# Two transformer-like blocks of two layers on one core: residual stream kept by token, second matrices with stationary activations

**Profiler page.** One profiled execution on the slowest core, in us unless ns is written; L12 is line 12 of the kernel. 1 busy time (PEld: TensorE's weight loads), 2 busy tenths in 40 slices (PEclk: granted clock), 3 DMA queues, 4 the chain that ended last, 5 costly groups with the idle time before them and its releaser, 6 DMA issues. The chain is left out here.

```text
span 3136.3 us, 48084 instructions
## 1 busy us (share of the span) xinstructions
PE 2693.7 (86%) x20302; PEld 2568.4 (82%) x20302; DVE 1417.2 (45%) x2109; ACT 1411.2 (45%) x1977; POOL 960.4 (31%) x438
## 2 busy tenths in 40 slices
PE   7988879978889999888799788897877897877997
PEld 7988769967889999888699588897765897855987
DVE  3335545664343233364454733332343664353663
ACT  4446434534344344463355343443443663433662
POOL 3433212412334334333124133342211333301332
PEclk9999889988989999998899799998877898866998
DMA  5544301613445555441026044454311454411453
GB/s 178 183 148 135 94 1 48 182 41 105 164 141 182 177 161 182 135 142 54 1 88 182 1 148 161 149 182 147 103 56 54 131 166 150 113 44 54 148 162 108
DMA packets 337218, 376.36 MB, mean 120 GB/s; under 512 B 24934, under 2 KB 281836, under 8 KB 337004
## 3 DMA queue, kind: packets, MB, share of 16 engines
q1 hardware_dynamic: 335296, 371.21, 38.1%
q10 hardware_dynamic: 1708, 2.08, 0.2%
HBM read 372.14 MB, written 1.06 MB: 119 GB/s over the span
## 5 line engine op out<-in xcount | busy, mean ns | idle before, releaser
L377 PE MATMUL psum<-x_split,w_hi 128*128 128x256 f32 x5640 | 1624.4, 288 | 115.6 <-DVE x_split L1434 59.9
L378 PE MATMUL psum<-x_split,w_hi 128*128 128x256 f32 x5640 | 1614.1, 286 | 0.0
L379 PE MATMUL psum<-x_split,w_lo 128*128 128x256 f32 x5640 | 1612.8, 286 | 0.0
L225 POOL TENSOR_TENSOR w_lo<-raw,w_hi 128x1024 fp32r<-128x1024 f32 x354 | 863.2, 2440 | 1702.6 <-ACT w_hi L203 1702.5
L377 PEld LDWEIGHTS psum<-x_split,w_hi 128*128 128x128 f32 x5640 | 1101.1, 195 | 134.7 <-DVE x_split L1434 67.1
L378 PEld LDWEIGHTS psum<-x_split,w_hi 128*128 128x128 f32 x5640 | 1101.6, 195 | 0.3
L379 PEld LDWEIGHTS psum<-x_split,w_lo 128*128 128x128 f32 x5640 | 1100.8, 195 | 0.0
L203 ACT CAST w_hi<-raw 128x1024 fp32r<-128x1024 f32 x708 | 734.3, 1045 | 480.7 <-PE psum L379 454.0
L213 DVE TENSOR_TENSOR w_lo<-raw,w_hi 128x1024 fp32r<-128x1024 f32 x354 | 500.1, 1413 | 780.0 <-ACT w_hi L203 780.0
L1448 DVE SCALAR_TENSOR_TENSOR act<-pad,pv,act 128x256 f32<-128x256 f32 x288 | 159.6, 619 | 85.9 <-ACT act L960 85.9
L975 ACT CAST x_split<-hid 128x512 fp32r<-128x512 f32 x66 | 41.0, 620 | 186.0 <-DVE hid L1478 186.0
(11 more groups left out here) (287 smaller groups left out, 2416.8 us busy)
## 6 DMA issues: line engine op xcount, KB each, us to landing
raw<-in_w_in SPq DMA_DIRECT2D x448, 256.0 KB, 3.0
raw<-in_ffn_w_in SPq DMA_DIRECT2D x352, 256.0 KB, 3.1
raw<-in_ffn_w_out SPq DMA_DIRECT2D x176, 256.0 KB, 2.9
raw<-in_w_up SPq DMA_DIRECT2D x176, 256.0 KB, 3.0
raw<-in_w_down SPq DMA_DIRECT2D x88, 256.0 KB, 3.0
raw<-in_ssm_w_branch SPq DMA_DIRECT2D x64, 256.0 KB, 3.0
raw<-in_dn_w_branch SPq DMA_DIRECT2D x32, 256.0 KB, 2.9
raw<-in_w_out SPq DMA_DIRECT2D x32, 256.0 KB, 3.2
```

Of the source, the lines that this page charges most:

```text
L225: self.nc.gpsimd.tensor_tensor(self.lo[b % SPL][:, :], self.raw[b % RAW][:, :], self.hi[b % SPL][:, :].bitcast(F32), ALU.subtract).then_in ...
L377: nc.tensor.matmul(out, hi, xh, start=first, stop=False, skip_group_check=True)
L378: nc.tensor.matmul(out, hi, xl, start=False, stop=False, skip_group_check=True)
L379: return nc.tensor.matmul(out, lo, xh, start=False, stop=final, skip_group_check=True)
```

**Old kernel.**

| what | us |
|---|---|
| median of 3 runs | 3137.85 (3137.12 to 3138.45) |
| profiled execution | 3137.83 |
| its span | 3136.3 |
| PE busy in the span | 2693.7 (86%) |
| VectorE, ScalarE, GpSimd busy | 1417.2, 1411.2, 960.4 |
| mean granted clock | 0.90 |

**Reference program.**

```python
def rms_norm(x, w):
    xf = x.astype(jnp.float32)
    y = xf * lax.rsqrt(jnp.mean(xf * xf, axis=-1, keepdims=True) + EPS)
    return (y * w.astype(jnp.float32)).astype(x.dtype)
...
        h = h + 0.5 * swiglu(rms_norm(h, ffn1_norm[l]), ffn1_w_in[l], ffn1_w_out[l])
        u = rms_norm(h, mix_norm[l])
...
        merged = (jax.nn.sigmoid(gate_s) * (y_s @ ssm_w_branch[l])
                  + jax.nn.sigmoid(gate_d) * (y_d @ dn_w_branch[l]))
        h = h + merged @ w_out[l]
        h = h + 0.5 * swiglu(rms_norm(h, ffn2_norm[l]), ffn2_w_in[l], ffn2_w_out[l])
    return rms_norm(h, final_norm)
...
        h = rms_norm_2(x, ln_mix_pre[l])
        x = x + rms_norm_2(hybrid_mixer(h, rel_bias, ...), ln_mix_post[l])
        h = rms_norm_2(x, ln_ffn_pre[l])
        x = x + rms_norm_2(conv_ffn(h, w_up[l], conv_w[l], conv_b[l], w_down[l]), ln_ffn_post[l])
```

**Modification.**

`h` now lies by token: 128 tokens on the partitions, two tiles t, 1024 features in a row; the input is loaded straight into it and the output stored straight from it in four pieces. The product of a second matrix, of the gate columns and of the output matrices is turned round: 128 tokens of the activations are stationary, and 512 columns of the weights move (`pe_by_token`). The last block marks each quarter (token tile, half of the features) as it ends (`rows_made`), and its readers wait for the quarter. The gates and the delta branch's and output matrices use banks 0 to 3.

A norm squares by token with the sum over features taken by the same activation (`act_square`). The inverse root of 128x2 elements is multiplied into a diagonal on VectorE, and PE turns and scales a chunk with it, two plain fp32 matmuls of 128x128 per chunk; ScalarE and VectorE take high and low part out of PSUM, 128x256 each, with the gain. Four chunks are turned ahead, the other four between the matmuls of the first unit, each of whose chunks waits for its own low part. A post norm reads the result where it lies in PSUM; its gain and the final norm's are copied to all partitions by DMA (`spread_row`), the post gains on ScalarE's queue ahead of each second mixer, which waits for them. The sum before the output matrix is turned back by 16 transposes.

```diff
-def pe_rows(k, x, first, final):
+def pe_by_token(k, banks, x, hi, lo, first, final):
+
+    for t, bank in enumerate(banks):
+        xh, xl = k.xh(x)[:, tile(t)], k.xl(x)[:, tile(t)]
+        nc = k.nc
+        nc.tensor.matmul(bank, xh, hi, start=first, stop=False, skip_group_check=True)
+        nc.tensor.matmul(bank, xh, lo, start=False, stop=False, skip_group_check=True)
+        yield nc.tensor.matmul(bank, xl, hi, start=False, stop=final, skip_group_check=True)
+
+
+def pe_rows(k, x, base, first, final, *event):
+
 
     b, hi, lo = k.pe_block()
-    for t in range(8):
-        out = k.bank(4 + t // 2)[:, (t % 2) * S:(t % 2) * S + S]
-        cols = slice(t * P, t * P + P)
-        ins = pe_split_mm(k.nc, out, hi[:, cols], lo[:, cols], k.xh(x), k.xl(x), first and t % 2 == 0, final)
+    for half in range(2):
+        cols = slice(half * 512, half * 512 + 512)
+        banks = [k.bank(base + 2 * t + half) for t in range(2)]
+        for t, ins in enumerate(pe_by_token(k, banks, x, hi[:, cols], lo[:, cols], first, final)):
+            if final and (t, half) != (1, 1):
+                ins.then_inc(*k.x_pe.up(*event, "rows", t, half))
     ins.then_inc(*k.w_used.up(b))
...
+def pe_turn(k, s, l, c):
+
+    for t in range(2):
+        if c == 0:
+            k.nc.tensor.wait_ge(*k.x_dve.at(s, l, "diag", t))
+        ins = k.nc.tensor.matmul(k.turned(c)[:, tile(t)], k.h[:, t, tile(c)], k.diag[:, t, :], start=True, stop=True,
+                                 skip_group_check=True)
+    ins.then_inc(*k.x_pe.up(s, l, "turned", c))
...
+def pe_next(k, s, l):
+
+    def ready(kc):
+        k.nc.tensor.wait_ge(*k.x_dve.at(s, l, "x_lo", kc))
+        if kc < 4:
+            pe_turn(k, s, l, kc + 4)
+    return ready
...
-    nc.tensor.wait_ge(*k.x_dve.at("mix", l, "gated_s", 3))
+        pe_rows(k, 8 + kc, 4, kc == 0, kc == SI // P - 1, "ssm_w", l)
+    nc.tensor.wait_ge(*k.x_act.at("gate", l, "read", 3, 1))
...
+def act_square(k, src, t, half, event):
+
+    k.nc.scalar.activation(k.token(k.by_token(), t, half), src, FN.Square,
+                           accum_out=k.sq_sums[:, 2 * half + t:2 * half + t + 1]).then_inc(*event)
...
+def act_turned(k, s, l, gain, after):
+
+
+    nc = k.nc
+    for t in range(2):
+        for half in range(2):
+            nc.scalar.wait_ge(*after(t, half))
+            act_square(k, k.token(k.h, t, half), t, half, k.x_act.up(s, l, "sq", t, half))
+    act_inv_root(k, s, l)
+    for c in range(ND):
+        nc.scalar.wait_ge(*k.x_pe.at(s, l, "turned", c))
+        nc.scalar.activation(k.xh(c), k.turned(c), FN.Identity, scale=gain(c)).then_inc(*k.x_act.up(s, l, "x_hi", c))
...
+        for n in range(2):
+            nc.scalar.dma_start(k.post_gain[:, n, :], spread_row(io["post_gains"], 2 * l + n)).then_inc(
+                *k.par_landed.up("post", l, n))
+        nc.scalar.wait_ge(*k.par_landed.at("post", l, 1))
...
+def dve_turned(k, s, l, gain):
+
+    nc = k.nc
+    dve_sq_sums(k, s, l)
+    nc.vector.wait_ge(*k.x_act.at(s, l, "rs"))
+    for t in range(2):
+        nc.vector.tensor_scalar(k.diag[:, t, :], k.ident(), k.rs_t[:, t:t + 1], None, ALU.mult).then_inc(
+            *k.x_dve.up(s, l, "diag", t))
+    for c in range(ND):
+        nc.vector.wait_ge(*k.x_act.at(s, l, "x_hi", c))
+        nc.vector.scalar_tensor_tensor(k.xl(c), k.turned(c), gain(c), k.xh(c).bitcast(F32), ALU.mult,
+                                       ALU.subtract).then_inc(*k.x_dve.up(s, l, "x_lo", c))
```

More of the change, by code:

```diff
@@ L483, in pe_mixer1 @@
     nc = k.nc
[L484 to L488, removed]
+    pe_norm(k, "mix", l)
+    blocks = [pe_unit_half(k, k.bank(0), half, pe_next(k, "mix", l)) for half in range(2)]
+    for half, (b, hi, lo, _) in enumerate(blocks):
         pe_small_extra(k, half, hi, lo).then_inc(*k.w_used.up(b))
@@ L505, in pe_mixer1 @@
     nc.tensor.wait_ge(*k.sm_dve.at(l, SG - 1, 1, "y"))
-    pe_project(k, "gate", l, 8, lambda u: [read("gate", u - 4)] if u >= 4 else [])
+    for u in range(4):
+        for t in range(2):
+            if u >= 2:
+                nc.tensor.wait_ge(*k.x_act.at("gate", l, "read", u - 2, t))
+        for kc in range(ND):
+            if kc % 2 == 0:
+                b, hi, lo = k.pe_block()
+            cols = slice(kc % 2 * 512, kc % 2 * 512 + 512)
+            banks = [k.bank(2 * (u % 2) + t) for t in range(2)]
+            for ins in pe_by_token(k, banks, kc, hi[:, cols], lo[:, cols], kc == 0, kc == ND - 1):
+                pass
+            if kc % 2:
+                ins.then_inc(*k.w_used.up(b))
     nc.tensor.wait_ge(*k.sm_act.at(l, SG - 1, "rs"))
@@ L896, in pe_program @@
     nc = k.nc
-    token = flat(k.tmp[:, :, :]).rearrange("p (t d) -> p t d", t=2)
     nc.tensor.wait_ge(*k.landed.at("con1"))
+    for t in range(2):
+        nc.tensor.wait_ge(*k.x_landed.at(t))
     nc.tensor.wait_ge(*k.memset.at("eps"))
[L900 to L904, removed]
     for l in range(L):
@@ L908, in pe_program @@
         pe_ffn(k, "ffn2", l)
-    nc.tensor.wait_ge(*k.x_dve.at("final", 0, "squares"))
-    pe_sum(k, k.bank(7), 2, "final", 0, "sum")
     pe_bias(k)
@@ L1127, in act_mixer1 @@
     act_ssm(k, l)
-    act_units(k, "gate", l, 8, FN.Sigmoid, k.gates, 0)
-    act_read(k, "gate", l, 7, FN.Sigmoid, k.gates)
+    for u in range(5):
+        for q in range(4 if u < 4 else 0):
+            k.act_hi()
+        if u:
+            nc.scalar.wait_ge(*k.used("gate", l, 4 * u))
+            for t in range(2):
+                nc.scalar.activation(k.token(k.gates, t, u - 1), k.bank(2 * ((u - 1) % 2) + t), FN.Sigmoid).then_inc(
+                    *k.x_act.up("gate", l, "read", u - 1, t))
     for _ in range(SI // P + DH):
@@ L1591, in dve_mixer1 @@
         k.dve_lo()
-    nc.vector.wait_ge(*k.used("ssm_w", l, SI // P))
-    nc.vector.wait_ge(*k.x_act.at("gate", l, "read", 7))
-    for b in range(4):
-        nc.vector.tensor_tensor(flat(k.tmp[:, 2 * b:2 * b + 2, :]), k.bank(4 + b), flat(k.gates[:, 2 * b:2 * b + 2, :]),
-                                ALU.mult).then_inc(*k.x_dve.up("mix", l, "gated_s", b))
+    nc.vector.wait_ge(*k.x_act.at("gate", l, "read", 1, 1))
+    y, gates = k.by_token(), (lambda t, half: k.token(k.gates, t, half))
@@ new lines, in dve_mixer1 @@
+    for half in range(2):
+        for t in range(2):
+            g = gates(t, 2 + half)
+            nc.vector.wait_ge(*rows_made(k, "dn_w", l, "dn_w", DH, t, half))
+            nc.vector.tensor_tensor(g, k.bank(2 * t + half), g, ALU.mult).then_inc(
+                *k.x_dve.up("mix", l, "gated_d", t, half))
+            nc.vector.wait_ge(*k.x_dve.at("mix", l, "gated_d", t, half))
+            nc.vector.tensor_tensor(k.token(y, t, half), k.token(y, t, half), g, ALU.add).then_inc(
+                *k.x_dve.up("mix", l, "merged", t, half))
```

319 lines of the change are left out of this document (170 added, 149 removed).

**Predicted.** PE was taken to bound the kernel, busy 86% of the span, mostly with fp32r 128x256 matmuls, and standing between the matrices around norms. Terms: 55.6 + 5.2 + 51.6 = 112 us, so 3138 - 112.4 = 3025 us, range 2996 to 3068.

**Effect.** Faster: a run takes 3.3% less time than it did.

The changed kernel takes 3032.27 us in the median of four runs (3029.52 to 3036.2), the kernel before 3137.48 (3135.67 to 3138.45): the ratio is 0.9666, with an interval of 0.965 to 0.9683, 105 us less. The forecast was 3025, with a range of 2996 to 3068. The profiled execution is the shortest of the four (3029.52, span 3028.0), so its span is compared with that of before, 3136.3: 108.3 us less. PE's busy time fell by 40 us only, its instructions by 2668; its share rose from 86% to 88%, so most of what went was time in which PE stood still.

What follows compares the result with a forecast made beforehand.

Steps and rivals of the forecast that it cites:

- A: Turned matrices, 244 blocks: 512-wide matmuls start 0.22 us apart, a block takes 2.64 instead of 2.88 us; 55.6 us gained.
- B: First mixer's end: PE no longer waits 2.58 us for the gated product before the delta branch's matrix; 5.2 us gained.
- C: Norms, start and end: earlier adds, squares by token, turning by PE, direct stores; 51.6 us gained in all.
- Nearest is plain fp32: Turned matrices: plain fp32 128x256, two cycles a column and 0.22 us apart, taken as the new matmul's price.
- at 512 the load has room: Turned matrices: loading a stationary tile takes 0.11 us beside the stream, as long as the stream at 256 columns.
- by columns: Rival, turned matrices: 512 columns cost 0.24 us, A gains nothing, B and C remain, 57 us; 3081 us, 10%.
- two cycles a column: Rival (slower), turned matrices: wide moving weights lose the one-pass rate, 0.44 instead of 0.22 us; about 3670 us, 3%.
- the far faster stream: Rival, turned matrices: wide matmuls well over a column a cycle, PE outruns the feed, A 239 us; about 2840 us, 3%.
- the feed: Rival, turned matrices: weights come at no more than 186 GB/s, a block takes 2.82 us, A falls to 15; about 3066, 8%.
- I take nothing: Second stop, in front of the output matrix: keeps DVE's length, gains some overlap, gets 16 transposes; no gain counted.
- the same: Norm before layer 1's second mixer: gain as at the conv norm, 8.3 us, less the copied gains' load; 4 us left.
- norms barely shorter: Rival, norms: PE turns at half clock, each hop costs half a microsecond more, ten norms lose some 25 us; about 3050, 8%.

Runs made afterwards that it cites:

- the ones: Changed kernel plus plain fp32 matmuls of ones in PE's stop ahead of each turn, into a bank nobody reads: 3013.81 us, ratio 0.9609.
- the run that lacks one of them: Changed kernel, but every reader of a turned matrix's result waits for the end of its last block instead of its quarter: 3062.48 us, ratio 0.975.
- the later load: Changed kernel with post gains loaded after the second mixer's pre-norm and layer 1's parameters ahead of the last post norm: 3015.01 us, ratio 0.9611.
- the single runs above: Changed kernel with 64 of 128 tokens stationary, 3035.22 us; PE's gated-product wait restored, 3028.25; that plus products waiting for the whole SSM matrix, 3050.21.

**Why the prediction was right, and where it was not.**

The time was 7 us from the forecast, the sign and size were right. But the parts were off by more, and in both directions. The table sets the prediction's terms beside the profiled spans; each place is the difference of the distance between two PE stops in the two timelines, less 0.159 us (2.880 less 2.721) for each turned block in it. So A counts every block as if it ran at the full clock, and what the half clock takes away stands in the other rows.

| part | predicted | measured |
|---|---|---|
| A: 244 blocks | 55.6 | 38.7 |
| B: end of the first mixer, two layers | 5.2 | 11.5 |
| C: plain norms, five | 12.6 | 16.5 |
| C: post norm with conv norm, two | 16.6 | 14.5 |
| C: norm before layer 1's second mixer | 4 | 6.6 |
| C: ahead of layer 0's second mixer | 2 | 3.9 |
| C: start | 2 | 3.0 |
| C: end | 14.4 | 14.7 |
| attention, which the change leaves alone | 0 | -2.7 |
| first mixers' other stages, output matrix of the second | 0 | 1.6 |
| sum | 112.4 | 108.3 |

**A, mis-sized by 17 us.** The step that failed is "Nearest is plain fp32", with its reason that "at 512 the load has room": I took 0.22 from plain fp32, whose two cycles a column leave next to nothing beyond 213 ns (0.216 between two starts behind the first), and put 0.227 (35 us) as a bound "if the 0.013 ... comes once per matmul". It does: the rows of the same type at the full clock, 0.120 against 0.107, were the nearer ones. The Trainium skill, TensorE: Matmul & The Clock Gate, section Wait — 56ns, not 53.3ns?, knows a fixed cost per matmul that shows only at the full clock. The kind agrees with this case: 0.43 for 512 columns at half clock is 512 cycles of 1.2 GHz with nothing to see beyond them. Its size, 2.5 ns, doesn't agree for fp32r, where it is 13; it does for plain fp32 (0.216). The rivals by columns (0.24), two cycles a column (0.44) and the far faster stream (the 131 ns) are all out by the distance of 0.227. So is the feed: a stretch of the change (same columns as above), all but its first 2 us inside a second matrix, goes at 193 GB/s with PE without a gap, above the 186 I had as the most (the kernel before itself has 189 from 743 to 833 us):

```profile
1000.00:1060.00 60.00, 60.00 (x275) 50.04 (x274) 14.86 (x13) 23.03 (x23) 26.31 (x11) 1.00 0.58 193
```

One sign named for A failed: the last second matrix was to take 58 instead of 63 us, but it took 62.0 after 64.9: the starts are 0.227 and not 0.22 apart, and in both kernels its first blocks wait for low parts (see C).

**B, less than half of what came.** "The wait is 2.58 us ... 5.2" held, and so did its cause. "I take nothing" for the second stop did not: the products and sums by quarter and the 16 transposes between them bring the first output matmul 1.26 us closer to the last delta matmul (4.65 instead of 5.91), and PE, which works in between, keeps the full clock (1.00 from 841.6 to 863.6), while the kernel before had 0.91 from 862.2 to 887.6, behind its stop of 5.63 us.

**C, right in its places, low by 7.6 us.** Turns were to begin about 6 us after the last add starts; it is 5.5. The third block was to come 0.8 late at the feed-forward norms; PE's stop for it is there, but costs 0.56 us (0.68 between two starts instead of 0.12), at all three, which is 0.7 of the 3.9 us that the plain norms gave more. The rest is put down to the turn itself: it begins a little earlier, and the clock rose 4.0 us after its first matmul, not 5.1.

At the second mixers the norms themselves came near the forecast: up to the third unit they gave 2.3 for 2 and 4.5 for 4. The rest of the 3.9 and 6.6 lies further on, where some matmuls of 6 columns start 0.21 us apart in the kernel before and 0.11 in the change, at half clock and at the full one. But the 4 was reached over two slips that cancel: the prediction saw a second load in neither kernel. The gain was not "the same" as at the conv norm, since ACT waited for a load here in the kernel before, too:

```profile
2663.60 2.19 ACT L935 ACTIVATE tmp<-h 128x512 f32<-128x512 f32 x4 [8.07 <-DMA pv<-in_par]
```

PE's stop behind it was 13.93 us, against 11.49 at the conv norm. That adds 2.4 us to the 8.3. The copied gains were to take 4.3 of them; without both loads PE's stop is 6.8 shorter (20.19 less 13.40). If the parameters alone still cost the 2.4 of before, an estimate, 4.4 are the gains', as forecast. ACT's wait of over 5 us, named as a sign of being wrong, came: 10.28 us, 5.1 of them behind the last add.

The conv norm gave 14.5 instead of 16.6, but what fell short is the stage behind it. Up to the third unit the two norms gave 8.6 and 8.7, a little more than the 8.3 of the forecast. From the ninth unit on PE's stops for a low part come every 12.84 us in both kernels; PE gets there earlier and waits longer, and 7.8 and 7.9 are left. The first four blocks of the second matrix go at that pace too, 12.82 us against 12.84, so the wide matmuls gain nothing in them (0.6 us a layer), and the stop that ends them has grown from 1.09 to 1.57 us:

```profile
2527.36 0.47 PE L436 MATMUL psum<-w_hi,x_split 128*128 128x512 f32 x1 [1.57 <-POOL w_lo L241]
```

Stops for w_lo inside the second matrices were named as a sign against the forecast; there is this one in each layer of the second block, in the kernel before as well. The rival of norms barely shorter is out; its point, that PE at half clock sets the turn, is what the ones show, but the price was already in the sum.

So the total came out because an overestimate of 17 us in A met 14 us too little in B and C. The range covered this; that the total's error is smaller than those of its parts is luck and no merit of the sum.

**What to carry to other kernels.**

Price an instruction of a new size by its own type at both clocks: what is left beyond whole cycles was here a cost per instruction, and doubling the width halved it. Where several engines follow one another behind a matrix, mark its result piece by piece: here the quarters were worth some 26 us, against 37 for the wider matmuls. Where two measures remove the same stop, ask what each does alone: the run that lacks one of them tells. And count a stop of PE with the half clock behind it; filling short stops with matmuls that nobody reads was worth 28 us beyond the later load in the attention and norms, and as much again in the first mixer.

**What was not expected of the hardware.**

The fixed 13 ns of an fp32r matmul at the full clock, absent at half clock (0.43 for 512 columns), the same for 256 and 512 moving columns and not smaller with 64 stationary ones (0.230). Plain fp32, also 512 cycles and with a weight load for each record, shows only 2 to 3 of them (0.216). And how much a stage's length varies with the granted clock while its instructions stay the same: the attention took 86.8 and 94.5 us in two layers of one execution, at a mean clock of 0.67 and 0.55. This scatter of 8 us per stage moves from layer to layer between runs, and is why the single runs above are read from their stops and not from their totals.
